# Down products of the last feed-forward layer by seven block products instead of eight

## The edit

Only the last layer uses the new class. The down product is cut into blocks: token halves, column halves, and features by the parity of their tile, so that a pair of tiles (even, odd) gives 2 x 2 blocks on either side, and seven products of blocks do for eight. Four passes over the 11 pairs take two, two, one and two products (PASSES), each of 4 matmul groups of 128 tokens by 512 columns. Sums of hidden rows are made by VectorE after every odd step of the up phase and stored to DRAM beside the rows; sums of weights are made by VectorE after each load of the first two passes, and one of them is stored to DRAM in the first pass and loaded back in the third. The banks are copied or added into rows of SBUF between the passes, and the second half's sums are added there ahead of the final norm. The stages of the down phase are written out instead of looped.

```diff
+            if s == 1:
+                self.sums_of_hidden(dve, f)
...
+class SevenDown(FeedForward):
...
+    HALF = FT // 2
+    PASSES = ((0, 1), (0, 1), (1,), (0, 1))
...
+    def loads(self, n):
+        return (4, 5, 2, 4)[self.place(n)[0]]
...
+    def load(self, sp, n):
+        core, (p, i), s = self.core, self.place(n), n % 2
+        done, W, H = self.downs[s], self.raw_w[s], self.raw_h[s]
+        even, odd = self.w_down[2 * i].rearrange("p (c n) -> p c n", c=2), self.w_down[2 * i + 1].rearrange("p (c n) -> p c n", c=2)
+        first, later = slice(0, 512), slice(512, 1024)
+        if p == 0:
+            sp.dma_start(W[:, 0:2], even).then_inc(done.sem, 16)
+            sp.dma_start(W[:, 2:4], odd).then_inc(done.sem, 16)
+            sp.dma_start(H[:, 0], self.hidden_dram[2 * i][:, later]).then_inc(done.sem, 16)
+            sp.dma_start(H[:, 1], self.sums_dram[2 * i][:, 1]).then_inc(done.sem, 16)
+        elif p == 1:
+            sp.dma_start(W[:, 0], even[:, 1]).then_inc(done.sem, 16)
+            sp.dma_start(W[:, 1], odd[:, 1]).then_inc(done.sem, 16)
+            sp.dma_start(W[:, 2], even[:, 0]).then_inc(done.sem, 16)
+            sp.dma_start(H[:, 0], self.sums_dram[2 * i][:, 0]).then_inc(done.sem, 16)
+            sp.dma_start(H[:, 1], self.hidden_dram[2 * i][:, first]).then_inc(done.sem, 16)
+        elif p == 2:
+            sp.dma_start(W[:, 1], self.difference_dram[i]).then_inc(done.sem, 16)
+            sp.dma_start(H[:, 1], self.hidden_dram[2 * i + 1][:, first]).then_inc(done.sem, 16)
+        else:
+            sp.dma_start(W[:, 0], odd[:, 1]).then_inc(done.sem, 16)
+            sp.dma_start(W[:, 1], odd[:, 0]).then_inc(done.sem, 16)
+            sp.dma_start(H[:, 0], self.sums_dram[2 * i][:, 2]).then_inc(done.sem, 16)
+            sp.dma_start(H[:, 1], self.hidden_dram[2 * i + 1][:, later]).then_inc(done.sem, 16)
+
+    def difference_stored(self, n):
+        return (self.core.difference_stored0, self.core.difference_stored1)[n % 2]
+
+    def keep_difference(self, sp, n):
+        core = self.core
+        sp.wait_ge(core.weight_sums.sem, core.weight_sums.at(self.sums_made(n + 1)))
+        sp.dma_start(self.difference_dram[n], self.raw_w[n % 2][:, 2]).then_inc(self.difference_stored(n).sem, 16)
+
+    def early(self, n):
+        p, i = self.place(n)
+        return i if p == 2 and i < 8 else 8 + i if p == 3 else None
...
+        def store(f, f_even):
+            sp.wait_ge(core.hidden_sums.sem, core.hidden_sums.at(2 * f))
+            sp.dma_start(self.hidden_dram[f_even], cv[:, 0]).then_inc(core.stored0.sem, 16)
+            sp.dma_start(self.hidden_dram[f_even + 1], cv[:, 1]).then_inc(core.stored1.sem, 16)
+            sp.dma_start(self.sums_dram[f_even], self.s_rows[:]).then_inc(core.sums_stored.sem, 16)
+
+        def step(sp, f, s):
+            if not final(f):
+                sp.wait_ge(core.up_lo.sem, core.up_lo.at(3 * f + 3))
+                combined.load(sp, self.w_up, f + 1)
+            if s == 0 and (not isinstance(f, int) or f > 0):
+                store(f, f - 2)
+        self.walk(sp, step)
+        sp.wait_ge(core.up_lo.sem, core.up_lo.at(3 * FT))
+        sp.wait_ge(core.products.sem, core.products.at(7 * (FT - 1)))
+        sp.wait_ge(core.stored0.sem, core.stored0.at(8 * FT - 16))
+        sp.wait_ge(core.stored1.sem, core.stored1.at(8 * FT - 16))
+        sp.wait_ge(core.sums_stored.sem, core.sums_stored.at(8 * FT - 16))
+        self.load(sp, 0)
+        self.load(sp, 1)
+        store(FT, FT - 2)
+        for n, p, i in self.stages():
+            if n >= 2:
+                sp.wait_ge(core.down_lo.sem, core.down_lo.at(2 * n - 2))
+                if n - 2 < self.HALF:
+                    kept = self.difference_stored(n)
+                    sp.wait_ge(kept.sem, kept.at(16 * (n // 2)))
+                if n == self.HALF - 1:
+                    sp.wait_ge(core.stored0.sem, core.stored0.at(8 * FT))
+                    sp.wait_ge(core.stored1.sem, core.stored1.at(8 * FT))
+                    sp.wait_ge(core.sums_stored.sem, core.sums_stored.at(8 * FT))
+                self.load(sp, n)
+            if n < self.HALF:
+                self.keep_difference(sp, n)
+            if self.early(n) is not None:
+                core.enter(self.tail.mark)
+                self.tail.sync_early(sp, self.early(n))
+                core.enter(self.mark)
...
+    def multiplied(self, act, n):
+        core, (p, i) = self.core, self.place(n)
+        if self.last(n):
+            act.wait_ge(core.acc.sem, core.acc.at((8, 16, 20, 28)[p]))
+        else:
+            act.wait_ge(core.up_used.sem, core.up_used.at(n + 1 - p))
+
+    def high_of(self, act, n):
+        core, s, parts = self.core, n % 2, self.parts_of(n)
+        if n == 1:
+            act.wait_ge(core.products.sem, core.products.at(7 * FT))
+        if n >= 2:
+            self.multiplied(act, n - 2)
+        self.loaded(act, n)
+        act.activation(self.hid_hi[s][:, parts], self.raw_h[s][:, parts], ACT.Copy).then_inc(core.down_hi.sem, 1)
+        if n < 2 * self.HALF:
+            act.wait_ge(core.weight_sums.sem, core.weight_sums.at(self.sums_made(n + 1)))
+        act.activation(self.w_hi[s][:, parts], self.raw_w[s][:, parts], ACT.Copy).then_inc(core.down_hi.sem, 1)
...
+            if p == 0 and self.last(n):
+                for t in range(4):
+                    act.wait_ge(core.acc.sem, core.acc.at(t + 1))
+                    act.activation(self.y[:, 4 + t, 0:512], core.ps[:, t, :], ACT.Copy).then_inc(core.acc_used_act.sem, 1)
...
+    def sums_of_hidden(self, dve, f):
+        core, cv = self.core, self.cv
+        a21, a11, a22, a12 = cv[:, 0, 0:512], cv[:, 0, 512:1024], cv[:, 1, 0:512], cv[:, 1, 512:1024]
+        s1, s2, s4 = (self.s_rows[:, n] for n in range(3))
+        s3, at = a21, 2 * f - 2
+        dve.wait_ge(core.hidden.sem, core.hidden.at(f + 1))
+        need(dve, core.sums_stored, 8 * (f - 1))
+        dve.tensor_tensor(s1, a21, a22, ALU.add).then_inc(core.hidden_sums.sem, 1)
+        dve.wait_ge(core.hidden_sums.sem, core.hidden_sums.at(at + 1))
+        dve.tensor_tensor(s3, a11, a21, ALU.subtract).then_inc(core.hidden_sums.sem, 1)
+        dve.tensor_tensor(s2, s1, a11, ALU.subtract).then_inc(core.hidden_sums.sem, 1)
+        dve.wait_ge(core.hidden_sums.sem, core.hidden_sums.at(at + 3))
+        dve.tensor_tensor(s4, a12, s2, ALU.subtract).then_inc(core.hidden_sums.sem, 1)
+    def sums_of_weights(self, dve, n):
+        core, W, at = self.core, self.raw_w[n % 2], self.sums_made(n)
+        self.loaded(dve, n)
+        if self.place(n)[0] == 0:
+            b11, b12, b21, b22 = (W[:, c] for c in range(4))
+            t1 = t2 = b12
+            t4 = b21
+            dve.tensor_tensor(t1, b12, b11, ALU.subtract).then_inc(core.weight_sums.sem, 1)
+            dve.wait_ge(core.weight_sums.sem, core.weight_sums.at(at + 1))
+            dve.tensor_tensor(t2, b22, t1, ALU.subtract).then_inc(core.weight_sums.sem, 1)
+            dve.wait_ge(core.weight_sums.sem, core.weight_sums.at(at + 2))
+            dve.tensor_tensor(t4, b21, t2, ALU.subtract).then_inc(core.weight_sums.sem, 1)
+        else:
+            b12, b22, b11 = (W[:, c] for c in range(3))
+            t1, t3 = b12, b22
+            dve.tensor_tensor(t3, b22, b12, ALU.subtract).then_inc(core.weight_sums.sem, 1)
+            dve.wait_ge(core.weight_sums.sem, core.weight_sums.at(at + 1))
+            dve.tensor_tensor(t1, b12, b11, ALU.subtract).then_inc(core.weight_sums.sem, 1)
+    def low_of(self, dve, n):
+        core, s, parts = self.core, n % 2, self.parts_of(n)
+        if n < 2 * self.HALF:
+            self.sums_of_weights(dve, n)
+        dve.wait_ge(core.down_hi.sem, core.down_hi.at(2 * n + 1))
+        dve.tensor_tensor(self.hid_lo[s][:, parts], self.raw_h[s][:, parts], self.hid_hi[s][:, parts].bitcast(F32), ALU.subtract)\
+           .then_inc(core.down_lo.sem, 1)
+        dve.wait_ge(core.down_hi.sem, core.down_hi.at(2 * n + 2))
+        dve.tensor_tensor(self.w_lo[s][:, parts], self.raw_w[s][:, parts], self.w_hi[s][:, parts].bitcast(F32), ALU.subtract)\
+           .then_inc(core.down_lo.sem, 1)
...
+    def down_vector(self, dve):
+        core, y, ps, used = self.core, self.y, self.core.ps, self.core.acc_used_dve
+
+        def fold(out, a, b, after):
+            dve.wait_ge(core.acc.sem, core.acc.at(after))
+            dve.tensor_tensor(out, a, b, ALU.add).then_inc(used.sem, 1)
+        for n, p, i in self.stages():
+            if n + 1 < 4 * self.HALF:
+                self.low_of(dve, n + 1)
+            if p < 3 and self.last(n):
+                for t in range(4):
+                    first, later = y[:, t], y[:, 4 + t]
+                    x_bank, y_bank = ps[:, t, :], ps[:, 4 + t, :]
+                    if p == 0:
+                        dve.wait_ge(core.acc_used_act.sem, core.acc_used_act.at(t + 1))
+                        fold(later[:, 512:1024], later[:, 0:512], y_bank, 5 + t)
```

(219 more changed lines are left out.)

34 lines of the change are left out of this document (20 added, 14 removed).

## The program it belongs to

```python
def conv_ffn(h, w_up, conv_w, conv_b, w_down):      # h: 1024 tokens x 1024, D_FF = 2816
    u = h @ w_up
    gate, val = u[..., :D_FF], u[..., D_FF:]
    gp = jnp.pad(gate, ((0, 0), (1, 1), (0, 0)))
    gate = gp[:, :-2] * conv_w[0] + gp[:, 1:-1] * conv_w[1] + gp[:, 2:] * conv_w[2] + conv_b
    return (jax.nn.silu(gate) * val) @ w_down       # 1024 x 2816 @ 2816 x 1024

x = x + gate_f * rmsnorm_2(conv_ffn(h, w_up[i], conv_w[i], conv_b[i], w_down[i]), g_post_ffn[i])   # i = 0, 1
```

## Baseline

| | |
|---|---|
| time, median of 3 runs (lowest, highest) | 3433.38 us (3431.3, 3433.94) |
| profiled execution: its time, its span | 3428.09 us, 3426.3 us |
| TensorE busy, share of the span | 3315.7 us, 97% |
| VectorE busy | 2151.2 us, 63% |
| ScalarE busy | 1736.1 us, 51% |
| granted TensorE clock, mean | 0.988 |

### One profiled run, no edit

How to read it: one execution, slowest core, us unless ns; L and a number is a source line. 1 busy time by engine, 2 the same in 40 slices (tenths; PEclk the granted TensorE clock), 3 DMA queues, 4 the chain that set the end, 5 groups by cost and what they waited for, 6 DMA issues and landing times. The chain is left out here.

```text
span 3426.3 us, 57684 instructions
## 1 busy us (share of the span) xinstructions
PE 3315.7 (97%) x18405; PEld 2921.8 (85%) x18405; DVE 2151.2 (63%) x4448; ACT 1736.1 (51%) x4099; POOL 1399.6 (41%) x1778
## 2 busy tenths in 40 slices
PE   8999999999999999999999989999999889999999
PEld 7899788999999987788998878888787778888787
DVE  7567673555777777547887575656347775655335
ACT  3678226668777772325665453333335643433333
POOL 6465544555666765213333434443002234443000
PEclk9999999999999999999999999999999899999999
DMA  8211773111212116300000322222465122222464
GB/s 304 69 31 48 275 261 105 38 42 56 63 55 68 57 63 236 137 1 25 0 0 18 112 80 74 91 75 85 145 207 169 50 74 86 80 86 86 136 202 159
DMA packets 111989, 338.31 MB, mean 99 GB/s; under 512 B 11793, under 2 KB 40385, under 8 KB 102978
## 3 DMA queue, kind: packets, MB, share of 16 engines
q1 hardware_dynamic: 111810, 336.12, 28.4%
HBM read 274.18 MB, written 61.10 MB: 98 GB/s over the span
## 5 line engine op out<-in xcount | busy, mean ns | idle before, releaser
L2133 PE MATMUL ps<-down_high,hidden_high 128*128 128x512 f32 x688 | 268.9, 391 | 7.3 <-DVE hidden_low L2000 4.4
L2134 PE MATMUL ps<-down_low,hidden_high 128*128 128x512 f32 x688 | 267.8, 389 | 0.0
L2135 PE MATMUL ps<-down_high,hidden_low 128*128 128x512 f32 x688 | 267.7, 389 | 0.0
L1998 DVE TENSOR_TENSOR down_low<-down_raw,down_high 128x1024 fp32r<-128x1024 f32 x86 | 108.4, 1261 | 248.2 <-ACT down_high L1911 248.0
L2069 PE MATMUL ps<-columns_combined,up_high_even 128*128 128x512 f32 (+1 forms) x648 | 247.1, 381 | 12.2 <-DVE columns_combined L4174 2.8
L2070 PE MATMUL ps<-columns_combined,up_high_even 128*128 128x512 f32 (+1 forms) x648 | 246.0, 380 | 0.0
L2071 PE MATMUL ps<-columns_combined,up_low_even 128*128 128x512 f32 (+1 forms) x648 | 245.9, 380 | 0.0
L2069 PE MATMUL ps<-columns_combined,up_high_odd 128*128 128x512 f32 x616 | 240.5, 390 | 5.5 <-DVE gates L2006 5.5
L2070 PE MATMUL ps<-columns_combined,up_high_odd 128*128 128x512 f32 x616 | 240.4, 390 | 0.0
L2071 PE MATMUL ps<-columns_combined,up_low_odd 128*128 128x512 f32 x616 | 240.2, 390 | 0.0
L1911 ACT ACTIVATE down_high<-down_raw 128x1024 fp32r<-128x1024 f32 x86 | 91.1, 1060 | 284.5 <-PE ps L2135 271.8
(11 more groups left out here) (460 smaller groups left out, 10096.0 us busy)
## 6 DMA issues: line engine op xcount, KB each, us to landing
mod_weights<-in_w_mod SPq DMA_DIRECT2D x48, 1024.0 KB, 6.3
up_raw<-in_w_up SPq DMA_DIRECT2D x44, 1024.0 KB, 4.9
down_raw<-in_w_down SPq DMA_DIRECT2D x88, 512.0 KB, 3.7
hidden_columns<-hidden SPq DMA_DIRECT2D x44, 512.0 KB, 2.6
hidden_columns<-hidden_columns SPq DMA_DIRECT2D x88, 256.0 KB, 3.9
w_unit_raw<-in_w_in_b SPq DMA_DIRECT2D x22, 768.0 KB, 4.5
x_kept<-x SPq DMA_DIRECT2D x24, 512.0 KB, 2.9
group_rows<-unit_rows SPq DMA_DIRECT2D x64, 132.0 KB, 1.8
```

Of the source, the lines that this page charges most:

```text
L2133: nc.tensor.matmul(out, h_hi[to][:, t], down_hi[to][:, cols], start=begin, stop=False)
L2134: nc.tensor.matmul(out, h_hi[to][:, t], down_lo[to][:, cols], start=False, stop=False)
L2135: last = nc.tensor.matmul(out, h_lo[to][:, t], down_hi[to][:, cols], start=False, stop=(end and to == self.slot(h, f, s)))
```

## Forecast, written ahead of the run

The prediction took TensorE to bound the last layer's down products, and asked whether loads keep it fed. Its terms, 29 + 8 + 10 + 4 - 30 = plus 21 us, gave 3455 us, range 3426 to 3476.

## Measured

Run time went up by 2.0%.

The changed kernel took 3500.73 us (median of four runs, 3495.19 to 3501.98) against 3432.78 us before, timed beside it: ratio 1.0195, 95% interval 1.0177 to 1.0213, that is 68 us slower. The forecast was 3455 us, with a range up to 3476.

A forecast was written before the change was run, and what follows sets the result against it.

The forecast's parts named there:

- TensorE's saving: Last layer's down products: 924 matmuls instead of 1056, at 0.2265 us each, take minus 29.9 us on TensorE.
- The sums in the up phase fit into VectorE's idle time: Up phase of the last layer: the added sums find room while VectorE is idle and cost 0.
- A stage of the first pass: Down phase, first pass: load and three dependent sums in a row take about 8.7 us, not 5.44; plus 29 us over nine stages.
- The start of the first pass: Down phase: hidden sums and a 1.8 MB store precede the third load, high and low parts follow the sums; plus 8 us.
- The second and third pass: Down phase: 1.25 MB per stage and 1 MB per 2.72 us ask more than transfers give easily; plus 10 us.
- The ending: After the last matmuls: 7.3 us grows by four folds and four tiles that finish together; plus 4 us.

## Review

### Why the prediction was wrong

The direction was right, the size was not: 3455 us forecast, 3500.73 us measured. The main cause of the measured slowdown is that the work around the seven products doesn't fit beside them, in two places that were both shown by undoing them; they make up 41 to 46 of the 68 us (gained together and added up singly), and the rest is read from traces. The load of a stage waits for the sums of the stage before it: with the difference store issued by ScalarE instead of SyncE alone the kernel took 3479.25 us, 21.5 us less. And the sums of hidden rows stand in VectorE's queue ahead of an addition that TensorE waits for: with these sums left out alone it took 3476.00 us, 24.7 us less. With the sums cut to one column the gain was 19.6 us, and this together with ScalarE's store gained 41.2 us, the sum of the two to within 0.1 us. Term by term:

- **TensorE's saving, minus 29.9 us: right.** 924 matmuls at 0.2265 us need 209.3 us against 239.2 us for 1056. TensorE's busy time in the down phase fell only from 240.7 to 230.7 us, as the first pass's matmuls took 75.8 us instead of 59.8; but a stage slowed in this way took 7.74 us, still less than the 9.34 us from one stage to the next that the loads set.
- **"The sums in the up phase fit into VectorE's idle time: 0": wrong, and the step that failed.** The up phase grew from 433.8 to 463.8 us, 30 of the 47 us between the forecast's 21 us and the measured 68 us. I took a low busy share (62% of the up phase) for room. VectorE's addition into the odd gates was only 0.7 us ahead of TensorE's need in the even steps, and the sums stand in front of it: 2.87 us more, ten waits of about 2.16 us. The waits for the gates went from 2.1 to 24.2 us. Without the sums' instructions the up phase took 437.1 us. The rest of the 30 us is, by the traces alone, 2.7 us at the start of the down phase, where the first weight sums stand ahead of the first low parts, and some 5 us of slower matmuls after the waits: after two of the ten they ran at half pace for some 3 us, after the other eight only the first is recorded longer (0.47 to 0.50 us instead of 0.39).
- **A stage of the first pass (a load, then three weight sums, then the next load) at 8.7 us, plus 29 us: right in mechanism, somewhat short.** Its own terms, 6.5 us and three times 0.685 us, add up to 8.6. It took 9.34 us, plus 35 us. Load 6.5 us, three sums 2.15 us, issue 0.4 us, one after the other. That bandwidth did not force this was shown by ScalarE's store: same bytes, 7.29 us a stage. What remains there is, by its timeline, again an order: the store beside a load lands in 5.7 us and holds its slot. No run took that order away, so that bandwidth has a share in the 7.29 us is not excluded.
- **The start of the first pass, plus 8 us: short.** From the first matmul to that of the third stage 25.3 us passed instead of 10.9: plus 14. TensorE waited 5.9 and 5.6 us; the third load was issued only at 3222.43, when the first difference store, queued behind 1.8 MB of hidden rows and sums, had landed.
- **The second and third pass, plus 10 us: right in the sum, by some luck.** Both were expected to lose; the second lost 0.8 us at 248 GB/s, the third, with the old rows' loads beside it, 10.1 us; the fourth, forecast with nothing, lost 1.8 us.
- **The ending, plus 4 us: short.** It grew from 6.9 to 13.8 us. The last matmuls of the four late tiles end within 2.04 us of each other (one every 0.68 us up to 3479.74), and VectorE works 3.2 us on each (0.68, 1.22 and 1.28 us).

The terms as measured, -29.9 + 30.0 + 35.1 + 14.4 + 12.7 + 6.9, with 1.4 us ahead of the up phase and less 3.5 us that the down phase before also lost above its floor, give 67.1 us, the difference of the two spans. The start of the down phase, the third pass and the ending were read from the traces only; no run undid them, and ScalarE's store without any hidden sums was not run.

### What to carry to other kernels

Before work is put into an engine's idle time, find the instruction behind it that someone waits for, and by how much it is early: 0.7 us decided here, not 38% of idle time. Idle time beside another engine may be none: sums moved to where VectorE was idle ran beside GpSimd's subtractions and took 3.99 and 2.77 us instead of 0.69, and the kernel took 3517.28 us, 16.6 us more. When a queue that issues loads is made to wait for a computation (to store its result, say), every load behind it waits too, and double buffering is gone without a buffer less (9.34 us a stage here, 7.29 with the store on another queue). Fewer products give a stage no more time: its 24 matmuls take 5.44 us in both kernels, but a stage of the first pass moves 1.75 MB instead of 0.75.

### What the runs showed of the hardware

- A VectorE instruction of 128x512 with both operands in SBUF took 0.69 us alone and 2.76, 2.77 or 3.99 us while GpSimd ran a subtraction out of SBUF; GpSimd's of 128x1024 went from 2.40 to as much as 2.85 us. The size of VectorE's instruction did not matter: one of 128x1, 0.16 us alone, took 2.40 us beside a GpSimd subtraction of 2.39 us, and the one of 3.99 us ended 0.55 us after GpSimd's of 3.62 us.
- A 256 KB store landed in 2.2 us ahead of a load on the same queue and in 5.7 us issued from another engine behind a load's start.
- After some waits TensorE ran for a while at half its pace, the lower of its two clock levels (1.2 instead of 2.4 GHz). After an idle time of 5.63 us the first matmul is recorded with 0.80 us instead of 0.39, the first ten starts are followed by the next after 0.37 to 0.59 us, the others after 0.23, and the stage took 7.74 us (3233.38 to 3241.12, granted clock 0.72) instead of 5.44. In the changed kernel's first pass half pace followed the waits of 3.24 to 5.92 us, at once or after a few matmuls, and neither those of 0.96 to 1.75 us nor the 3.07 us ahead of that pass; in its up phase it followed two of ten waits of about 2.16 us. The granted clock of the first pass is 0.84, against 1.00 in the second pass, where TensorE had work almost throughout. In the slowest up phase, with the sums moved behind the addition, half pace followed all nine waits of about 3 us, and the clock is 0.94; TensorE's waits of 29.2 us came with a phase 50.6 us longer than before.
